# An output projection by seven products of block sums instead of eight block products

### Which function is being tuned?

```python
h = _rmsnorm(x, norm_pre[l])
c = _split_cols(h @ w_in[l])
...                                   # o_a, o_b, o_c, o_d: each (tokens, 256), times its SiLU gate
mix = jnp.concatenate([o_a, o_b, o_c, o_d], axis=-1)
x = x + _rmsnorm(mix @ w_out[l], norm_post[l])
```

### What was edited?

The output product of tiles 1 to 7 is split into two token halves, two halves of the 1024 inputs and two halves of the 1024 outputs. Seven products of 12 matmuls each (`piece`) replace eight blocks of 12. Four sums of token blocks (`token_sums`, on GpSimd, then split into hi and lo by ScalarE and VectorE) are made for each tile; four sums of weight blocks (`block_terms`) are made once, between tiles 1 and 2, split, and kept in DRAM together with the four blocks of `w_out` and the columns `c_q` of `w_in`. From tile 2 on, these 1 MB units are streamed through two buffers (`ring`, where `wo_hi` was), eight for each tile; `wo_lo` becomes work space, and the SBUF columns of `c_q` hold the token sums. The seven products go into two PSUM banks; ScalarE copies (`take`) and VectorE adds (`add`) gather them into SBUF (`Y`), from which the norm and the output are taken. The last tile's output weights are loaded again into columns of `w_hi` and `w_lo`. The lists of all five engines are in a new order.

```diff
+UNITS = ("c_q", "P1", "P6", "P5", "P7", "P4", "P3", "P2")
+PIECES = dict(P1=("A11", "B11", 0), P6=("S2", "T2", 0), P5=("S1", "T1", 1), P7=("S3", "T3", 0), P4=("A22", "T4", 0),
+              P3=("S4", "B22", 1), P2=("A12", "B21", 1))
+STORED = ("B11", "B12", "B21", "B22", "T1", "T3", "T4", "T2", "c_q")
...
+        store = nc.dram_tensor("w_store", (len(STORED), 128, 8 * 512), F16, kind="Internal").ap()
...
-        x_halves = [XRES[:, 512 * n:512 * n + 512].bitcast(F16) for n in range(2)]
+        ring = [wo_hi[:, 4 * n:4 * n + 4, :].rearrange("p k n -> p (k n)") for n in range(2)]
+        work = wo_lo[:, :, :].rearrange("p k n -> p (k n)").bitcast(F32)
+        Y = [work[:, 1024 * n:1024 * n + 1024] for n in range(2)]
+        KEEP_D, KEEP_A = [work[:, 2048 + 512 * n:2560 + 512 * n].rearrange("p (j t) -> p j t", j=2) for n in range(2)]
+        sums = work[:, 3072:4096]
...
+            def load_blocks(kk):
+                if kk == 0:
+                    sp.wait_ge(once["wst"], 16 * 10)
+                    sp.wait_ge(once["ot"], 2)
+                for m in range(2):
+                    if kk:
+                        sp.wait_ge(once["blo"], 2 * kk - 1 + m)
+                    k = kk + 4 * m
+                    sp.dma_start(blocks_in[:, 1024 * m:1024 * m + 1024], a["w_out"][128 * k:128 * k + 128, :]
+                                 ).then_inc(once["wold%d" % m], 16)
+            def keep_blocks(kk):
+                for m in range(2):
+                    sp.wait_ge(once["blo"], 2 * kk + 1 + m)
+                    for q, name in enumerate((("T1", "T3"), ("T4", "T2"))[m]):
+                        sp.dma_start(stored(name)[:, :, kk], blocks_out(kk)[:, m, :, 512 * q:512 * q + 512]
+                                     ).then_inc(once["tst%d" % (kk % 2)], 16)
+            def load_unit(t, n):
+                if n >= 2:
+                    sp.wait_ge(*(filled(t, "c_q") if n == 2 else at("pp", t - 1, n - 2)))
+                elif t > 2:
+                    sp.wait_ge(*at("pp", t - 2, 6 + n))
+                else:
+                    sp.wait_ge(once["tst%d" % n], 16 * 8)
+                if t == 2 and n == 0:
+                    sp.wait_ge(once["wst"], 16 * 10)
+                name = PIECES[UNITS[n]][1] if n else "c_q"
+                sp.dma_start(ring[n % 2], store[STORED.index(name)]).then_inc(s["rg%d" % (n % 2)], 16)
...
+        def block_terms(kk):
+            b = [blocks_in[:, 512 * n:512 * n + 512] for n in range(4)]
+            for m in range(2):
+                pool.wait_ge(once["wold%d" % m], 16 * (kk + 5))
+            for out, x, y in ((0, 1, 0), (1, 3, 1), (3, 3, 0), (2, 2, 3)):
+                pool.wait_ge(*own(pool))
+                pool.tensor_tensor(b[out], b[x], b[y], ALU.subtract).then_inc(*give1(pool, "badd"))
+        def token_sums(i, p):
+            over, under = (product_of(i, "AB"[p]), product_of(i, "CD"[p]))
+            pool.wait_ge(*at("mg", i, place(i, "CB"[p]) + 1))
+            if p == 0:
+                pool.wait_ge(*at("slo", i, 1))
+            elif i == 1:
+                pool.wait_ge(once["wst"], 16 * 10)
+                pool.wait_ge(once["ot"], 2)
+            else:
+                pool.wait_ge(*at("ss", i - 1, 2))
+            if p == 1 and i + 1 >= TURNED:
+                pool.wait_ge(*at("hx", i + 1, 32))
+                pool.wait_ge(*at("hl", i + 1, 32))
+            S_ = sums.rearrange("p (n j t) -> p n j t", n=4, j=2)
+            A1, A2_ = over[:, :, 0:CH], over[:, :, CH:TT]
+            B1, B2_ = under[:, :, 0:CH], under[:, :, CH:TT]
+            pool.wait_ge(*own(pool))
+            pool.tensor_tensor(S_[:, 0], A2_, B2_, ALU.add).then_inc(*give1(pool, "pool"))
+            pool.tensor_tensor(S_[:, 2], A1, A2_, ALU.subtract).then_inc(*give1(pool, "pool"))
+            pool.wait_ge(*own(pool))
+            pool.tensor_tensor(S_[:, 1], S_[:, 0], A1, ALU.subtract).then_inc(*give1(pool, "pool"))
+            pool.wait_ge(*own(pool))
+            pool.tensor_tensor(S_[:, 3], B1, S_[:, 1], ALU.subtract).then_inc(*give(pool, "sa", i, 2 - p))
...
+            whi, wlo = w_hi, w_lo
+            if name == "c_q" and i >= 2:
+                if 0 in js:
+                    pe.wait_ge(*unit_at(i, 0))
+                held = ring[0].rearrange("p (s k n) -> p s k n", s=2, k=KD)
+                whi, wlo, col = held[:, 0], held[:, 1], 0
             for j in js:
-                for n, (w, h) in enumerate(((w_hi, hi), (w_hi, lo), (w_lo, hi))):
+                for n, (w, h) in enumerate(((whi, hi), (whi, lo), (wlo, hi))):
...
+        def left_of(name, kk):
+            if name[0] == "S":
+                n, col = 2 * int(name[1]) - 2 + kk // 2, AT["c_q"] + 128 * (kk % 2)
+                return [t[:, n, col:col + 128] for t in (w_hi, w_lo)]
+            k, c = {"A11": (kk, 0), "A12": (4 + kk, 0), "A22": (4 + kk, 1)}[name]
+            return [t[:, k, c * CH:c * CH + CH] for t in m_of(1)]
+        def piece(i, name):
+            n = UNITS.index(name)
+            left, _, bank_n = PIECES[name]
+            pe.wait_ge(*unit_at(i + 1, n))
+            if name == "P1":
+                pe.wait_ge(*at("mlo", i, place(i, "B") + 1))
+                if i == 1:
+                    pe.wait_ge(*at("yo", 0, 1))
+                    pe.wait_ge(*at("hlo", 2, 4))
+                else:
+                    pe.wait_ge(*at("tc", i - 1, 4))
+            elif name == "P6":
+                pe.wait_ge(*at("slo", i, 2))
+                pe.wait_ge(*at("tc", i, 1))
+            elif name == "P5":
+                if i > 1:
+                    pe.wait_ge(*at("ca", i - 1, 3))
+                    pe.wait_ge(*at("nl", i, 2))
+            elif name == "P7":
+                pe.wait_ge(*at("tc", i, 2))
+            elif name == "P4":
+                pe.wait_ge(*at("tc", i, 3))
                 pe.wait_ge(*at("mlo", i, 4))
-                if c == 1:
-                    pe.wait_ge(*at("yo", i, 1))
-                elif i + 1 < TURNED:
-                    pe.wait_ge(*at("hlo", i + 1, 4))
-                else:
-                    pe.wait_ge(*at("yo", i - 1, 2))
-            for p, (x, w) in enumerate(((hi, wo_hi), (hi, wo_lo), (lo, wo_hi))):
-                for k in range(KD):
-                    m = pe.matmul(op[0:C, 512 * n:512 * n + 512], x[:, k, c * CH:c * CH + C],
-                                  w[:, k, 512 * n:512 * n + 512], start=(p == 0 and k == 0), stop=(p == 2 and k == KD - 1))
-            m.then_inc(sem("yp", i), 1)
+            elif name == "P3":
+                pe.wait_ge(*at("ca", i, 1))
+            else:
+                pe.wait_ge(*at("ca", i, 2))
+            w = unit_view(n)
+            first_of_bank = name in ("P1", "P5", "P2")
+            out = op[:, 512 * bank_n:512 * bank_n + 512]
+            for q, (x, v) in enumerate(((0, 0), (0, 1), (1, 0))):
+                for kk in range(4):
+                    m = pe.matmul(out, left_of(left, kk)[x], w[:, v, kk, :], start=(first_of_bank and q == 0 and kk == 0),
+                                  stop=(q == 2 and kk == 3), skip_group_check=not first_of_bank)
+            m.then_inc(*give(pe, "pp", i, n))
...
+        def blocks_hi(kk, m):
+            act.wait_ge(once["badd"], 4 * kk + 2 * m + 2)
+            if kk >= 2:
+                act.wait_ge(once["tst%d" % (kk % 2)], 16 * 4)
+            elif m == 0:
+                act.wait_ge(once["wst"], 16 * 10)
+                act.wait_ge(once["ot"], 2)
+            act.activation(blocks_out(kk)[:, m, 0, :], blocks_in[:, 1024 * m:1024 * m + 1024], ACT.Copy, scale=SW
+                           ).then_inc(*give1(act, "bhi"))
+        def sums_hi(i, p):
+            act.wait_ge(*at("sa", i, 2 - p))
+            if i == 1:
+                act.wait_ge(*filled(1, "c_q"))
+                act.wait_ge(once["wst"], 16 * 10)
+            else:
+                act.wait_ge(*at("pp", i - 1, 7))
+            act.activation(w_hi[:, p:KD:2, AT["c_q"]:AT["c_q"] + GW], sums.rearrange("p (n t) -> p n t", n=4), ACT.Copy
+                           ).then_inc(*give(act, "shi", i, 2 - p))
+        def take(i, n):
+            act.wait_ge(*at("pp", i, (1, 2, 4, 5)[n]))
+            if n == 0 and i == 1:
+                act.wait_ge(once["blo"], 8)
+            elif n == 0:
+                act.wait_ge(*at("yo", i - 1, 2))
+            act.activation(Y[n // 2][:, (0, 512, 512, 0)[n]:(512, 1024, 1024, 512)[n]], op[:, 0:512], ACT.Copy
+                           ).then_inc(*give(act, "tc", i, n + 1))
...
+        def blocks_lo(kk, m):
+            dve.wait_ge(once["bhi"], 2 * kk + m + 1)
+            if kk >= 2:
+                dve.wait_ge(once["tst%d" % (kk % 2)], 16 * 4)
+            v = blocks_out(kk)[:, m]
+            dve.scalar_tensor_tensor(v[:, 1], blocks_in[:, 1024 * m:1024 * m + 1024], SW, v[:, 0], ALU.mult, ALU.subtract
+                                     ).then_inc(*give1(dve, "blo"))
+        def sums_lo(i, p):
+            dve.wait_ge(*at("shi", i, 2 - p))
```

(85 more changed lines are left out.)

905 lines of the change are left out of this document (489 added, 416 removed).

### What does the profiler show before the change?

One profiled execution on the slowest core, in us unless ns is written; L12 is line 12 of the kernel. 1 busy time (PEld: TensorE's weight loads), 2 busy tenths in 40 slices (PEclk: granted clock), 3 DMA queues, 4 the chain that ended last, 5 costly groups with the idle time before them and its releaser, 6 DMA issues.

```text
span 971.9 us, 24291 instructions
## 1 busy us (share of the span) xinstructions
PE 941.3 (97%) x10428; PEld 708.6 (73%) x10428; DVE 609.0 (63%) x1051; ACT 430.6 (44%) x835; POOL 366.4 (38%) x456
## 2 busy tenths in 40 slices
PE   3999999999999999999999999999999999999997
PEld 3866888766886588766886588857886677857783
DVE  6988886358753774448753675537754576447654
ACT  7966465333552354432642343433643334414423
POOL 1464440376006630267005640268004650067200
PEclk9999999999999999999999999999999999999999
DMA  9900531001310113001310104001220104001101
GB/s 336 383 18 5 183 96 65 1 14 54 69 42 2 44 35 99 1 1 45 79 54 2 44 24 109 2 1 46 66 66 2 45 23 88 1 1 46 66 7 44
DMA packets 41548, 56.08 MB, mean 58 GB/s; under 512 B 27808, under 2 KB 28633, under 8 KB 41433
## 3 DMA queue, kind: packets, MB, share of 16 engines
q1 hardware_dynamic: 41441, 54.53, 18.2%
HBM read 38.46 MB, written 9.86 MB: 50 GB/s over the span
## 4 chain that ended last, share of the span: by engine, by line
PE 69%; DVE 13%; ACT 8%; DMA 4%; issue 3%; POOL 2%; SPq 1%; DVEq 0%; ACTq 0%; POOLq 0%
PE pj L874 33%; PE op L1161 15%; PE pj L893 8%; DVE A L2234 3%; PE sc L964 2%; DVE xres L2127 2%; DMA h<-xres 1%; ACT xres L1534 1%; PE sc L1205 1%; PE op L1205 1%; ACT w_hi L1505 1%; DMA wo_hi<-in_w_units 1%; PE m L1073 1%; DVE wo_lo L2111 1%; PE pj L926 1%
## 5 line engine op out<-in xcount | busy, mean ns | idle before, releaser
L874 PE MATMUL pj<-h,w_hi 128*128 128x256 f16 (+1 forms) x3456 | 382.3, 264 | 0.5 <-ACT VI L1627 0.3
L874 PEld LDWEIGHTS pj<-h,w_hi 128*128 128x128 f16 x3456 | 308.2, 98 | 50.1 <-issue 9.2
L874 PE MATMUL pj<-h,w_lo 128*128 128x256 f16 (+1 forms) x1728 | 208.1, 263 | 0.0
L874 PEld LDWEIGHTS pj<-h,w_lo 128*128 128x128 f16 x1728 | 157.3, 98 | 17.4
L2234 DVE COPY_PREDICATED A<-cu8w,sc 64x384 f32<-64x384 uint8 (+1 forms) x168 | 74.0, 441 | 34.6 <-PE sc L964 31.3
L715 POOL TENSOR_TENSOR G<-B 128x256 f32<-128x256 f32 x17 | 12.2, 720 | 169.5 <-DVE B L2160 159.0
L2224 DVE COPY A<-sc 64x256 f32<-64x256 f32 x28 | 11.8, 421 | 86.6 <-PE sc L964 86.4
L893 PE MATMUL pj<-w_hi,h 128*128 128x512 f16 (+1 forms) x272 | 63.3, 379 | 0.0
L731 POOL TENSOR_TENSOR G<-G,Q 128x256 f32<-128x256 f32 x17 | 14.1, 828 | 113.9 <-ACT K L1485 96.6
L1161 PE MATMUL op<-wo_hi,m_hi 128*128 128x512 f16 x224 | 53.0, 379 | 0.0
L2452 DVE SCALAR_TENSOR_TENSOR X<-X 128x512 f32<-128x512 f32 x32 | 22.1, 692 | 49.2 <-ACT X L1485 46.8
(11 more groups left out here) (358 smaller groups left out, 1656.3 us busy)
## 6 DMA issues: line engine op xcount, KB each, us to landing
xin<-in_x_prompt SPq DMA_DIRECT2D x16, 512.0 KB, 4.4
wo_hi<-in_w_units SPq DMA_DIRECT2D x16, 512.0 KB, 7.4
xres<-in_x_prompt SPq DMA_DIRECT2D x15, 512.0 KB, 3.6
out_y_prompt<-xres SPq DMA_DIRECT2D x14, 512.0 KB, 2.6
wo_lo<-in_w_units SPq DMA_DIRECT2D x12, 512.0 KB, 7.0
xres<-in_w_out SPq DMA_DIRECT2D x8, 256.0 KB, 3.2
gpost<-in_w_out SPq DMA_DIRECT2D x8, 256.0 KB, 3.0
m_hi<-in_x_prompt SPq DMA_DIRECT2D x1, 512.0 KB, 5.4
```

What stands on the lines that cost most here:

```text
L874: m = pe.matmul(b[:, j * T:(j + 1) * T], w[:, k, col + 128 * j:col + 128 * j + 128], h[:, k, :], start=(n == 0 and k == 0), stop=(n == 2 a ...
```

### How fast was the old version?

| | |
|---|---|
| device time, median of 3 runs | 973.33 us (973.2 to 974.08) |
| span of the profiled execution | 971.9 us |
| PE busy | 941.3 us, 97% |
| PEld busy | 708.6 us, 73% |
| DVE busy | 609.0 us, 63% |
| ACT busy | 430.6 us, 44% |
| POOL busy | 366.4 us, 38% |
| DMA | 56.08 MB, mean 58 GB/s |
| PE in the chain that ended last | 69% |

### Did it help?

The edit cost 4.2% of the run time.

The kernel became slower: 1013.5 us (1013.22 to 1016.76) against 973.3 us, a ratio of 1.042 (95% interval 1.040 to 1.043), 40 us more. Of the profiled executions the spans are 971.9 us before and 1011.6 us after.

A forecast was written before the change was run, and what follows sets the result against it. TensorE was taken to bound the kernel where the change acts; 973.3 us less 19.8 for 84 removed matmuls plus 3 for waits gave 956 us, between 949 and 967.

The forecast's parts named there:

- What bounds the kernel: Steady tiles: TensorE, busy 119.75 and 119.73 of 120 us, so time taken off it there shortens the span.
- I allow 3 us for waits there and at bank copies: One-time weight-block preparation before tile 2's `c_q`, and bank copies: waits add 3 us in all.
- weak spot: One-time preparation: VectorE already busy 105.5 of 120 us ahead of it, four serial weight steps, tile 2's `c_q` waiting.
- the strongest way to a slower end: Preparation, competing with tiles 1 and 2, comes some 25 us late, products wait a little: 980 us; slower overall 0.10.
- the estimate of 12 to 15 us a step: One-time preparation: each of four serial weight steps (load, four GpSimd subtractions, split, store) takes 12 to 15 us.
- they fit into the idle shares: Each tile: 5 to 7 us more on GpSimd, similar on VectorE and ScalarE, fit into those engines' idle time.
- The saving: Output products of seven tiles: 84 matmuls fewer at 0.236 us each, 19.8 us, all on the path.
- The products should rarely wait: Streaming: mostly 8 us or more of other TensorE work lies between a buffer's release and its next reader.
- estimate 5 to 7: Streaming: a unit of 1 MB takes 5 to 7 us to load.

### Why was the prediction wrong?

The prediction was 956 us (949 to 967), with a chance of 0.10 for slower; measured were 1013.5.

What bounds the kernel was read rightly: before, TensorE was busy for 119.7 of 120 us in the steady tiles.

The main cause is the stretch of tile 1 (from VectorE's first read of tile 1's `c_f` to that of tile 2's), where the one-time sums of weight blocks and the new lists meet. It took 155.6 us instead of 129.3, which is 26.3 of the 40 us. The step that failed is "I allow 3 us for waits there and at bank copies". The prediction named the one-time preparation as its weak spot and 25 us of delay as the strongest way to a slower end; that the stretch lost about as much is luck, as the prediction looked for the loss at tile 2's `c_q`, behind the serial chain of sums, and no such wait is in the trace. TensorE lost the time before that, in tile 1's own work.

TensorE's longest waits there were 4.2 and 2.9 us for a state update and a pooling output of VectorE, which the new list puts behind more of the steps that split `w_out`; GpSimd stood still for 15.3 us there instead of 6.5. With the old order of the first two tiles on four engines the first of these waits fell to 0.3 us, the second went, GpSimd's gap was 6.5 us again, and the kernel took 1005.9 us. Then the splits of the block sums stood in ScalarE's list ahead of keys that TensorE needed, a wait of 3.5 us; in VectorE's list they held up the `c_f` step of tile 2, 1.8 us. With these sums left out and the new order kept the kernel took 1007.9 us, and with both edits (and narrow token sums, which alone left this stretch as it was) 993.3 us with the stretch at 134.3. So 20 of the 40 us are shown to be order and sums together; which entries of the lists cost how much is not shown. The chain itself was slower than the estimate of 12 to 15 us a step: the four groups of subtractions began at 160.1, 178.9, 193.8 and 210.8 us, some 17 us apart.

The step that failed in tiles 2 to 7 is "they fit into the idle shares". The new work on GpSimd and VectorE was weighed against their mean share of a tile. GpSimd's added work was put at 5 to 7 us a tile, and the token sums took 6.8 (47.8 us for seven tiles); but in tiles 3 to 6 GpSimd's busy time grew by 12.8 us a tile and VectorE's by 9.0, of which the new splits and additions are 4.8. The rest is mostly old operations that took longer; that this comes from running at the same time is shown for one of them below. And the mean hid where the room was: between the last scores of the first branch (`scores(i, 0, LAST)`) and the first of the second (`scores(i, 1, 1)`) GpSimd was busy for 85% of the time before and after, and its second group of token sums stands right ahead of that place. There the new list of TensorE has 12.9 us of work in a tile, where the old one had 17.6. So TensorE's idle time grew by 3.4 us in a tile, against 1.8 saved. Narrow token sums alone did not remove the wait at that place (11.5 us in six tiles, 10.4 with the whole sums). Two entries of GpSimd's and ScalarE's lists, put back in tiles 2 to 7, gave 6.5 us in six tiles (668.2 us against 674.7; 662.7 before); with the old order of the first tiles, no sums of weight blocks and narrow token sums as well, they took 663.9. The waits that were then left, about 1.8 us a tile, all ended on VectorE, at the additions that gather the banks, at its copies of scores and at the convolution.

The saving was mis-sized. 84 matmuls at the mean of the old ones, 0.236 us, made 19.8 us, 2.8 a tile. That mean counts the time in which one run of matmuls overlaps with the next; from the start of one product to the start of the next a matmul takes 0.215 us, so 84 were worth 18.1 us at most. All of TensorE's work is 1.8 us a tile less; where the rest went is not shown.

"The products should rarely wait" held for the streaming: 1 MB landed in 4.9 us (estimate 5 to 7), and no wait was put down to a unit. It did not hold for the banks: the second product, P6, waited 1.1 us a tile for ScalarE's copy of the first, which stood behind exponentials that waited for GpSimd.

What stays open: with the old order of the first tiles, the two entries put back, no sums of weight blocks and narrow token sums the kernel still took 983.8 us, 10 above before, 7 of it in tile 1's stretch with the 5 MB of stores and 3 at the end; no run took these apart. No run put TensorE's own list in tiles 2 to 7 back, so its share of the loss there is open too.

### What carries over to other kernels?

Where one engine is full and the others are at half, the room on the others has to be read at the place where the new work goes, engine by engine in steps of a few us, and not as a share of the tile: here GpSimd was busy for 39% of the steady tiles and for 85% at the place that mattered. An item in a list that waits for a slow transfer holds up all that stands behind it: look for what the busiest engine needs from that list next, and put that ahead. When operations are taken off the bounding engine and small ones added elsewhere, the time between two of its steps shrinks as well (here from 17.6 to 12.9 us), and hand-offs that were hidden begin to show.

### What did the runs show of the hardware?

An operation of VectorE got longer when GpSimd ran at the same time. In one steady tile before, a scan on VectorE took 678 ns with GpSimd idle; after, it took 1207 where GpSimd was at work for the whole of it, and still 678 in the other branch, where GpSimd was idle. The groups of VectorE in such a tile, before:

```profile
L2160 DVE TENSOR_TENSOR_SCAN B<-cu8w,Q 128x256 f32<-128x256 uint8 x2 | 1.3, 678 | 0.1
```

and after:

```profile
L2428 DVE TENSOR_TENSOR_SCAN B<-cu8w,Q 128x256 f32<-128x256 uint8 x2 | 2.3, 1207 | 0.1
...
L2428 DVE TENSOR_TENSOR_SCAN B<-cu8w,K 128x256 f32<-128x256 uint8 x2 | 1.3, 678 | 0.1
```

```profile
440.68:444.68 4.00, 4.00 (x20) 1.86 (x19) 3.87 (x4) 0.34 (x1) 4.00 (x5) 1.00 0.01 4
```

In the 4 us around the two slow scans (441.8 to 444.2 us) GpSimd was busy throughout. The Trainium skill, page "SBUF — State Buffer", section "Who interferes with whom", states that a VectorE instruction with two inputs in SBUF contends with a GpSimd instruction that reads SBUF; the scan has two such inputs, and this trace agrees.

A wait of TensorE can cost more than its own length: with narrow token sums, after a wait of 1.90 us the granted clock was 0.89 and then 0.69 in stretches of 4 us, and eight matmuls took 3.42 us instead of 1.90, nearly twice as long, as at the lower level of 1.2 GHz. The eight were slow in five of six tiles (2.60 to 3.55 us), and TensorE's work in the six came out 7.8 us longer. The stretch of tile 1 lost 6.4 us at a lower clock too (131.0 against 124.6 us busy for the same matmuls, clock 0.90 against 0.97). The Trainium skill, page "TensorE: Matmul & The Clock Gate", section "What's actually happening", says that the clock follows how busy the engine has been and has the two levels 1.2 and 2.4 GHz; the traces agree. But in another tile of the same kernel a wait of 1.93 us at the same place left the clock at 1.00 and the eight matmuls at 1.90 us, so the length of a wait alone doesn't decide it.
